# Two neighbouring weight buffers filled by one transfer of 1 MB with rows of 8 KB

### Which function is being tuned?

```python
def second_block(x, ...):                       # D_MODEL = 1024, SEQ = 256, DEPTH_2 = 2
    for l in range(DEPTH_2):
        if l < N_A:
            mix = conformer_conv(x, a_w_pw1[l], a_b_pw1[l], ..., a_w_pw2[l], a_b_pw2[l])
        else:
            kv = x @ w_kv
            ...
            mix = diff_attention(x, k1, k2, v, b_w_q[j], ..., b_w_o[j], rel_bias, l)
        x = layer_norm(ALPHA * x + mix, ln_mix_g[l], ln_mix_b[l])
        ffn = grouped_moe(x, router_w, router_bias, moe_w_gate[l], moe_w_up[l], moe_w_down[l])
        x = layer_norm(ALPHA * x + ffn, ln_ffn_g[l], ln_ffn_b[l])

def grouped_moe(x, router_w, router_bias, w_gate, w_up, w_down):   # 16 experts of 512, 2 for a token
    ...
    def step(acc, ew):
        g_e, wg_e, wu_e, wd_e = ew
        h = jax.nn.silu(x2 @ wg_e) * (x2 @ wu_e)
        return acc + (h @ wd_e) * g_e[:, None].astype(x2.dtype), None
```

### What does the change do?

From half `PAIRS` on (the first 372 halves belong to the first block; the six after them are still loaded singly), two neighbouring halves are loaded by one transfer into two neighbouring places. The host lays each pair out so that a partition's 8 KB are contiguous. A pair's load waits until the second of the two places is free, and signals on the semaphore of the first place alone; both high splits of a pair wait on that one. TensorE, ScalarE's copies and VectorE's subtractions stay as they are.

```diff
+PAIRS = TWO + RING
...
         def split_hi(sc, x, turns=0, per=6):
 
             hi, _, n = parts(x)
-            sc.wait_ge(w_ready[x % RING], (turns * (per // RING) + x // RING + 1) * 16)
+            slot = x % RING // 2 * 2 if x >= PAIRS else x % RING
+            sc.wait_ge(w_ready[slot], (turns * (per // RING) + x // RING + 1) * 16)
...
+            def load_pair(half, slot):
+
+                two = t_w[bass.ds(half, 2)].rearrange("c p n -> (c p n)").rearrange("(p m) -> p m", m=CW)
+                sp.dma_start(ring[:, slot:slot + 2, :].rearrange("p c n -> p (c n)"), two)\
+                    .then_inc(w_ready[slot], 16)
+
+            def run_pairs(x, count, half):
+
+                turns_ = count // RING
+                if turns_ > 0:
+                    with sp.Fori(0, turns_) as t:
+                        for j in range(0, RING, 2):
+                            sp.wait_ge(lo_ready, t * RING + x + j + 1 - RING + 1)
+                            load_pair(t * RING + half + j, (x + j) % RING)
+                for j in range(turns_ * RING, count, 2):
+                    sp.wait_ge(lo_ready, x + j + 1 - RING + 1)
+                    load_pair(half + j, (x + j) % RING)
...
-                run(x, start + 4 - x, half)
+                run_pairs(x, start + 4 - x, half)
                 half += start + 8 - x
                 first_half = half - 8
-                run(start + 4, 4 * PASS - 8, half)
+                run_pairs(start + 4, 4 * PASS - 8, half)
                 half += 4 * PASS - 4
-                run(start + 4 * PASS - 4, 4, half)
+                run_pairs(start + 4 * PASS - 4, 4, half)
...
-    return out
+    paired = out[PAIRS:].reshape(-1, 2, P, HW_).transpose(0, 2, 1, 3)
+    return np.concatenate([out[:PAIRS], paired.reshape(-1, P, HW_)])
```

More of the change, by code:

```diff
@@ L722, in _ @@
                 with sp.If(fifth > 0):
-                    run(x, 4, group * PASS + first_half)
-                    run(x + 4, PASS - 8, group * PASS + (first_half + 8))
-                    run(x + PASS - 4, 4, group * PASS + (first_half + PASS + 4))
+                    run_pairs(x, 4, group * PASS + first_half)
+                    run_pairs(x + 4, PASS - 8, group * PASS + (first_half + 8))
+                    run_pairs(x + PASS - 4, 4, group * PASS + (first_half + PASS + 4))
                 with sp.Else():
-                    for j in range(RING):
+                    for j in range(0, RING, 2):
                         slot = (x + j) % RING
```

### Where does the old version spend its time?

How to read it: one execution, slowest core, us unless ns; L and a number is a source line. 1 busy time by engine, 2 the same in 40 slices (tenths; PEclk the granted TensorE clock), 3 DMA queues, 4 the chain that set the end, 5 groups by cost and what they waited for, 6 DMA issues and landing times. The chain is left out here.

```text
span 2178.0 us, 36687 instructions
## 1 busy us (share of the span) xinstructions
PE 2092.8 (96%) x12886; PEld 1861.6 (85%) x12886; DVE 1587.5 (73%) x2332; ACT 1295.0 (59%) x1976; POOL 30.2 (1%) x45
## 2 busy tenths in 40 slices
PE   7999998999999999999999999999999899999998
PEld 6999987899999999888888788788888797788886
DVE  4665466589987888655555579689999476799996
ACT  4334545454457777544444465578888464788884
POOL 1000000000000000000000000010000000100000
PEclk9999999999999999999999999999999999999999
DMA  5454522455554444555555522289999442499994
GB/s 196 165 165 166 173 78 98 154 185 183 183 176 144 137 139 142 184 193 193 193 193 193 193 86 78 78 305 367 367 373 361 159 137 93 154 369 372 374 366 179
DMA packets 119650, 437.91 MB, mean 201 GB/s; under 512 B 13482, under 2 KB 13525, under 8 KB 118896
## 3 DMA queue, kind: packets, MB, share of 16 engines
q1 hardware_dynamic: 117504, 426.82, 55.8%
q0 software_dynamic: 2032, 9.54, 1.3%
HBM read 432.63 MB, written 3.67 MB: 200 GB/s over the span
## 5 line engine op out<-in xcount | busy, mean ns | idle before, releaser
L545 ACT ACTIVATE wh<-ring 128x1024 fp32r<-128x1024 f32 x812 | 856.2, 1059 | 543.2 <-PE bank L818 519.2
L551 DVE TENSOR_TENSOR lows<-ring,wh 128x1024 fp32r<-128x1024 f32 x372 | 454.1, 1224 | 317.6 <-ACT wh L545 316.4
L816 PE MATMUL bank<-xh,wh 128*128 128x256 f32 x2080 | 602.5, 290 | 24.0 <-DVE xl L609 13.0
L817 PE MATMUL bank<-xl,wh 128*128 128x256 f32 x2080 | 591.7, 284 | 0.0
L551 DVE TENSOR_TENSOR wl<-ring,wh 128x1024 fp32r<-128x1024 f32 x440 | 529.5, 1223 | 81.0 <-ACT wh L545 64.9
L818 PE MATMUL bank<-xh,lows 128*128 128x256 f32 x1824 | 519.7, 285 | 0.0
L816 PEld LDWEIGHTS bank<-xh,wh 128*128 128x128 f32 x2080 | 402.3, 193 | 29.5 <-issue 23.2
L817 PEld LDWEIGHTS bank<-xl,wh 128*128 128x128 f32 x2080 | 402.6, 194 | 2.5 <-issue 2.4
L818 PEld LDWEIGHTS bank<-xh,lows 128*128 128x128 f32 x1824 | 353.6, 194 | 0.0
L816 PE MATMUL bank<-wh,xh 128*128 128x512 f32 (+1 forms) x704 | 258.4, 367 | 3.9 <-DVE xl L2360 1.2
L818 PE MATMUL bank<-wh,xl 128*128 128x512 f32 (+1 forms) x704 | 256.8, 365 | 0.0
(11 more groups left out here) (346 smaller groups left out, 2499.4 us busy)
## 6 DMA issues: line engine op xcount, KB each, us to landing
ring<-in_weights SPq DMA_DIRECT2D x812, 512.0 KB, 4.2
bias_rows<-big POOLq DMA_DIRECT2D x1, 1536.0 KB, 6.3
h<-in_x POOLq DMA_DIRECT2D x1, 1024.0 KB, 9.0
big<-in_keys POOLq DMA_DIRECT2D x1, 1024.0 KB, 5.0
kept_h<-big POOLq DMA_DIRECT2D x1, 1024.0 KB, 5.7
h<-kept_h POOLq DMA_DIRECT2D x1, 1024.0 KB, 5.0
pre_t<-in_last POOLq DMA_DIRECT2D x1, 1024.0 KB, 5.0
att_t<-bias_rows POOLq DMA_DIRECT2D x8, 128.0 KB, 2.5
```

Of the source, the lines that this page charges most:

```text
L545: nc.scalar.activation(hi, ring[:, x % RING, :], ACT.Copy).then_inc(hi_ready, 1)
L551: nc.vector.tensor_tensor(lo, ring[:, x % RING, :], hi.bitcast(F32), ALU.subtract)\
L816: nc.tensor.matmul(out, w[0], x[0], start=start, stop=False, **kw)
L817: nc.tensor.matmul(out, w[0], x[1], start=False, stop=False, **kw)
```

### What were the times without the change?

| what | value |
|---|---|
| median of 3 runs | 2174.26 us (2171.8 to 2178.63) |
| the profiled execution's own time | 2179.98 us |
| its span in the profile | 2178.0 us |
| TensorE matmul busy | 2092.8 us, 96% |
| VectorE, ScalarE busy | 1587.5 us (73%), 1295.0 us (59%) |
| hardware DMA queue | 426.82 MB, 55.8% of 16 engines' span |
| weight loads | 812 of 512 KB, landing after 4.2 us (median) |

### What was predicted before the run?

TensorE was taken to bound the two expert stages; a pair round of 8.1 to 8.5 us against its 8.46 would stall it about 0.09 us in some 64 rounds, 6 us in all, giving 2180 us, range 2169 to 2200.

### Did it help?

The edit cost 0.65% of the run time.

The kernel takes 2188.45 us (median of 4 runs, 2187.97 to 2189.4) against 2173.03 us before (4 runs), a ratio of 1.0065 with a 95% interval of 1.0049 to 1.0082: 15.4 us slower by the medians, 14 us by the ratio.

A forecast was written before the change was run, and what follows sets the result against it.

The forecast's parts named there:

- TensorE bounds the expert stages, so faster transfers give back next to nothing: Both expert stages: TensorE waited 0.6 us in 200, so faster transfers give back at most 2 to 3 us.
- A pair place needs landing + high split + two low splits, which stands right at TensorE's pace: Ring in the expert stages: landing, 1.06 us high split and two 1.22 us low splits, against TensorE's 8.46 us.
- A pair lands in about 4.3 us, the round is 8.1 to 8.5 us, the cost 0.09 us a round: Expert stages: 3.0 us for 512 KB plus 1.28 us; small TensorE stalls over some 64 rounds, 6 us in all.
- If a pair lands in 5.0 us, as a load of that size on GpSimd's queue did, the round is about 8.7 us and the cost 16 us: Slower-landing case in the expert stages: 0.25 us for each of 64 rounds, 16 us.
- ScalarE's lead of four halves hides jitter but not a longer round: Expert stages: ScalarE runs up to four halves ahead, which was to absorb jitter but not a longer round.
- The rival: 8 KB rows relieve a DMA system that is 99% taken: Expert stages: ScalarE's 8.2 us of DMA waits in 200 vanish, kernel about 2171 us; chance of faster 0.10.

### Why was the prediction right on the side and short on the size?

The forecast was 2180 us, 6 us slower, in a range of 2169 to 2200, with equal chances for no change and for slower. The kernel took 2188.45 us against 2173.03 us, 15.4 us slower (ratio 1.0065, interval 1.0049 to 1.0082). The main cause is the round trip of a pair of ring places, which grew past TensorE's pace: 8.78 us on average from one issue to the next into the same places, where six single places came round in the 8.51 us that TensorE asks. The two expert stages, of 64 such rounds, took 17.4 us longer. That it is the round that binds is seen from ScalarE, which now starts on a pair 0.12 us after it has landed and waits 38.4 us in 200 for loads (8.2 before), and from the run in which the pairing stayed but each load was cut to 768 KB: the loss was gone. About half of the 0.27 us comes from pairs that overlap in flight and land later (4.94 us on average where the median is 4.8); how far a lack of bandwidth has a part in that stays open, as the loads of 768 KB also moved a quarter less data.

- **TensorE bounds the expert stages, so faster transfers give back next to nothing.** Right. With loads of 768 KB in place of 1 MB, landing after 4.1 us, the kernel took 2175.65 us, a ratio to before of 1.0013 (0.9999 to 1.0026), and TensorE was busy for 60.00 of 60 us, as before.
- **A pair place needs landing + high split + two low splits, which stands right at TensorE's pace.** The mechanism was right. In the timeline one undisturbed round is 4.9 us from issue to high split, 1.1 to the low splits, 2.36 for these and 0.17 to the next issue: 8.51 us, which is TensorE's pace. ScalarE's wait for loads grew from 8.2 to 38.4 us in 200 us.
- **A pair lands in about 4.3 us, the round is 8.1 to 8.5 us, the cost 0.09 us a round.** This is the step that was mis-sized. A pair lands in 4.8 us (median; 4.94 on average in the stage): the second 512 KB add 1.5 us (4.8 against 3.3), not the 1.28 that the stage's best moments gave, and the base was the minimum of 3.0 us where the median is 3.3. With 4.8 us the same sum gives 8.6 to 9.0 us, and the round came to 8.78 us and the cost to 0.27 us a round, three times the forecast. The 0.09 us didn't follow from the sum either: 8.1 to 8.5 us lies almost wholly under the pace of 8.46 us that it was held against. So that the forecast had the right side rested on judgement more than on its numbers.
- **If a pair lands in 5.0 us, as a load of that size on GpSimd's queue did, the round is about 8.7 us and the cost 16 us.** Close to the 15.4 us measured, and with a good figure for the landing, but in part by luck: 0.7 us more of landing in the sum of 8.1 to 8.5 us makes 8.8 to 9.2 us, not 8.7, and a cost of over 20 us.
- **ScalarE's lead of four halves hides jitter but not a longer round.** Half right. ScalarE's waits for TensorE fell from 28.0 to 8.9 us in 200 us, so it ran out of its lead. But jitter wasn't hidden either: an undisturbed round is 8.51 us, no longer than the pace, and the mean is 8.78 us because rounds with a later landing or with other work in between (up to 10.23 us) are never made up for.
- **The rival: 8 KB rows relieve a DMA system that is 99% taken.** The share did fall, to 0.91 to 0.96 in the stages, but nothing was gained by it. With rows of 4 KB in the same transfer the kernel took 2189.83 us, as slow as with rows of 8 KB, at the same landing of 4.8 us. Nor was the high DMA share what bounded the kernel before: with pairs of 768 KB, at a share of 0.79, the kernel took 2175.65 us, no less than before.

Which half of the coarseness costs was not forecast, and the runs tell it. The kernel before with one wait added, so that the first split of a pair waits for both halves, took 2213.24 us. Two loads of 512 KB issued together when the second place is free, with that same wait, took 2214.64 us; without it, 2181.63 us. So it is the use of both halves together that costs: 40 us by itself, and 33 us on top of the late issue. The late issue costs 5 to 8 us by itself, and about 1 us on top of the other. The single large transfer gives part of that back: it lands 4.94 us after its issue on average, where the second of two loads, issued 0.55 us after the first, had landed only after 5.25 us, and the round was 8.78 us in place of 9.14. The change is thus a saving of some 26 us set against a coupling in pairs that costs 41.

The Trainium skill, in "DMA: Bandwidth & Descriptors", section "Bandwidth", advises to batch transfers to 1 MiB or more for at least 75% of the peak. Here the larger transfer does move more in the time of one landing (1 MB in 4.8 us, 512 KB in 3.3 us), but the kernel before had several small ones in flight and moved 364 to 376 GB/s with them, where the larger ones moved 347 to 364: following the rule added nothing to the rate here and lengthened the round. The same page's "Anatomy of one DMA" gives, for transfers issued from GpSimd, a fixed 2.0 us and the bytes at 436 GB/s; an estimate by it is 3.2 us for 512 KB and 4.4 us for 1 MB. On SyncE's queue this case measured 3.3 and 4.8 us, so the first agrees and the second is longer; three of GpSimd's own loads of 1 MB took 5.0 to 5.2 us, longer than its estimate too.

### What carries over to other kernels?

Before two buffers are joined into one transfer, write down the round of one place, from its load's issue through the landing and every user to the next issue, and hold it against the number of places times the pace of the engine that bounds the stage; six single places and three double ones hold the same bytes but not the same slack. A round that just equals the pace is already too long: here the late landings were not made up for, and the mean round was 0.27 us over the undisturbed one. Here the wait for both halves cost more than the late issue (33 to 40 us against 5 to 8), so where transfers must be joined, look at the landing: take its median from a transfer of that size, not from the best rate seen. Read a DMA share of 0.98 together with who waits for whom: here it stood beside a TensorE that hardly waited, and the slower kernel had the lower share.

### What did the runs show of the hardware that was not expected?

- Landing by size on SyncE's queue with little else in flight, medians: 3.3 us for 512 KB, 4.1 us for 768 KB, 4.8 us for 1 MB. That is about 0.75 us for each 256 KB, some 350 GB/s, less than the 364 to 376 GB/s that overlapping loads of 512 KB sustained in the kernel before, where each of them took 5.3 us (median) to land.
- Rows of 8 KB and of 4 KB land alike (4.8 us), but the DMA share from 1530 to 1590 us was 0.93 with rows of 8 KB and 0.98 with rows of 4 KB, at 358 and 355 GB/s. So the share doesn't tell how much room is left.
- Two loads issued one after the other by SyncE went out 0.55 us apart on average, though the issue itself is recorded with 0.33 us.
